# Decoder trunk step on one core: second-half down product in groups of two, three and three tiles, with small sums moved from GpSimd to VectorE

**Profiler page.** How to read it: one execution, slowest core, us unless ns; L and a number is a source line. 1 busy time by engine, 2 the same in 40 slices (tenths; PEclk the granted TensorE clock), 3 DMA queues, 4 the chain that set the end, 5 groups by cost and what they waited for, 6 DMA issues and landing times. The chain is left out here.

```text
span 2150.0 us, 34508 instructions
## 1 busy us (share of the span) xinstructions
PE 1960.2 (91%) x13738; PEld 1810.6 (84%) x13738; DVE 1281.6 (60%) x2240; ACT 862.0 (40%) x1737; POOL 476.6 (22%) x454
## 2 busy tenths in 40 slices
PE   6999999976888877998899999899999999899997
PEld 5999999966666653665799989899999999799896
DVE  6988864466888872314232357766666665344755
ACT  4332333455666761212222245433333333333544
POOL 2434322213655562222011124300000000000100
PEclk8999999985999997999999999999999999999999
DMA  6455531101000006454533324222222224622223
GB/s 209 129 183 158 172 125 42 40 6 40 1 1 20 1 1 235 141 158 131 159 87 93 87 83 138 70 70 85 84 72 80 76 85 159 213 88 74 82 87 95
DMA packets 209742, 207.60 MB, mean 97 GB/s; under 512 B 22678, under 2 KB 177788, under 8 KB 204271
## 3 DMA queue, kind: packets, MB, share of 16 engines
q1 hardware_dynamic: 197023, 155.32, 24.0%
q0 software_dynamic: 7104, 39.46, 5.4%
q10 hardware_dynamic: 5456, 10.62, 1.5%
HBM read 171.09 MB, written 38.43 MB: 97 GB/s over the span
## 5 line engine op out<-in xcount | busy, mean ns | idle before, releaser
L3417 PE MATMUL banks<-mixed_parts,ffn_w_h 128*128 128x264 f32 x2464 | 402.0, 284 | 0.0
L3417 PEld LDWEIGHTS banks<-mixed_parts,ffn_w_h 128*128 128x128 f32 x2464 | 342.9, 189 | 0.0
L3417 PE MATMUL banks<-mixed_parts,ffn_w_l 128*128 128x264 f32 x1232 | 253.6, 285 | 6.6 <-ACT kept_p L3032 4.2
L3433 PE MATMUL banks<-mixed_parts,ffn_w_h 128*128 128x264 f32 x1408 | 234.7, 290 | 0.0
L3433 PEld LDWEIGHTS banks<-mixed_parts,ffn_w_h 128*128 128x128 f32 x1408 | 201.0, 194 | 0.0
L3417 PEld LDWEIGHTS banks<-mixed_parts,ffn_w_l 128*128 128x128 f32 x1232 | 193.3, 189 | 7.3 <-issue 4.4
L2893 POOL TENSOR_TENSOR x_square_sums<-x_square_sums,x_square 128x528 f32<-128x528 f32 x21 | 30.0, 1428 | 635.1 <-ACT x_square L2970 635.0
L3433 PE MATMUL banks<-mixed_parts,ffn_w_l 128*128 128x264 f32 x704 | 149.2, 294 | 22.4 <-DVE mixed_parts L3189 12.8
L3189 DVE TENSOR_TENSOR mixed_parts<-mixed,mixed_parts 128x528 fp32r<-128x528 f32 x110 | 77.7, 708 | 124.0 <-ACT mixed_parts L3016 123.7
L89 PE MATMUL banks<-fm_hT_h,fm_w_l 128*128 128x352 f32 x648 | 147.7, 336 | 0.6 <-DVE hT_l L918 0.6
L680 POOL TENSOR_TENSOR fm_w_l<-fm_raw,fm_w_h 128x512 fp32r<-128x512 f32 x54 | 95.0, 1760 | 223.3 <-ACT fm_w_h L754 223.1
(11 more groups left out here) (538 smaller groups left out, 4372.8 us busy)
## 6 DMA issues: line engine op xcount, KB each, us to landing
ffn_raw<-in_w_ffn_in_dram SPq DMA_DIRECT2D x44, 512.0 KB, 5.2
act_copy<-ffn_act_rows SPq DMA_DIRECT2D x44, 264.0 KB, 2.2
mixed<-act_copy SPq DMA_DIRECT2D x44, 264.0 KB, 5.7
fm_raw<-in_w_in_dram SPq DMA_DIRECT2D x44, 256.0 KB, 3.1
ffn_down_raw<-in_w_ffn_out_dram SPq DMA_DIRECT2D x10, 1024.0 KB, 5.3
early_w_raw<-in_w_in_dram SPq DMA_DIRECT2D x32, 256.0 KB, 2.9
merge_raw<-in_w_in_dram SPq DMA_DIRECT2D x32, 256.0 KB, 2.9
merge_raw<-in_w_o_dram SPq DMA_DIRECT2D x32, 256.0 KB, 2.9
```

The lines of the kernel that those rows point to most:

```text
L3417: mm = pe.matmul(ps[:, bank + h, 0:HC], w[:, kt, :], m.mix_r[m.cell(h, kt)][:, m.MIX[name], part, :], start=(fresh and kt == 0 and j == 0) ...
L3433: mm = pe.matmul(ps[:, 2 * j + c, 0:HC], w[g % NSLOT][:, j, :], x[:, c, :], start=(kt == 0 and n3 == 0), stop=(kt == FT - 1 and n3 == 2))
```

**Old kernel.**

| what | value |
|---|---|
| median of 3 runs | 2149.1 us (2146.46 to 2156.3) |
| the profiled execution's own time | 2151.72 us, its span 2150.0 us, mean granted TensorE clock 0.958 |
| TensorE matmul (PE) busy | 1960.2 us, 91% |
| VectorE (DVE) busy | 1281.6 us, 60% |
| ScalarE (ACT) busy | 862.0 us, 40% |
| GpSimd (POOL) busy | 476.6 us, 22% |
| down product, `L3433` | first matmul starts at 1831.5 us, last at 2129.6 us |

**Task.**

```python
gm = jax.nn.sigmoid(g_mrg)
y = gm[..., :D_MODEL] * (h_a @ w_a) + gm[..., D_MODEL:] * (o_b @ w_b)   # merge
x = x + y @ w_o                                                         # output product
gate, up = jnp.split(rmsnorm(x, g_ffn) @ w_ffn_in, 2, axis=-1)
x = x + (jax.nn.silu(gate) * up) @ w_ffn_out                            # down product
return rmsnorm(x, norm_final)
```

**Modification.** The down product's second half takes groups of 2, 3 and 3 output tiles instead of 3, 3 and 2. The ring of down activations has three places instead of two. SyncE issues the loads of down weights and of activations in another order. VectorE adds a finished group to `x1` ahead of the next activation's split. The additions of the merge, of the squares and of the first weight sums go from GpSimd to VectorE; the first two `x` row loads get a buffer of their own and are issued at the stage's start; the first half's merged rows get their low part in a place of its own, so that seven of its eight splits stand before the last merge tile's end. ScalarE's first copies out of the banks (`keep`) in the feed-forward stand ahead of the last mixing copies. The time table of normalising (every second granule instead of each) and turning (from granule 35 instead of 29) moves. The cut diff:

```diff
+    NACT = 3
-        y_at = [(k.AT_OFF, k.QK_OFF, k.QK_OFF), ...
+        y_at = [(k.AT_OFF, k.QK_OFF + half, k.QK_OFF), ...
-        self.x_rows = k.at("x_rows", off + 8448, [P, 2, 5, P])
+        self.x_rows = [k.at(f"x_rows{i}", at, [P, 2, 5, P]) for i, at in enumerate((first_half + cell, off + 8448))]
-        ring_cells = [("p6", 6), ("p6", 7), ("p3", 0), ("p3", 1)]
+        ring_cells = [("p6", 6), ("p6", 7), ("p3", 0), ("p3", 1), ("p4", 0), ("p4", 1)]
-        for hf, groups in enumerate((((0, 1, 2, 3), (4, 5, 6, 7)), ((0, 1, 2), (3, 4, 5), (6, 7)))):
+        for hf, groups in enumerate((((0, 1, 2, 3), (4, 5, 6, 7)), ((0, 1), (2, 3, 4), (5, 6, 7)))):
-    D_SQUARE, D_TOTAL, D_ROOT, D_NORM, D_TURN, TURN_STEP = 2, 13, 14, 18, 29, 5
+    D_SQUARE, D_TOTAL, D_ROOT, D_NORM, D_TURN, TURN_STEP = 2, 13, 14, 18, 35, 5
...  sync
                 if n == FT + 1:
-                    for i in range(4):
-                        act_load(i)
+                    act_load(0)
+                    act_load(1)
                 ffn_load(n)
-                if 2 <= n <= FT + 1:
+                if 2 <= n <= FT:
                     for c in (1, 0):
                         store(n - 2, c)
                 if n == FT + 1:
+                    act_load(2)
+                    store(LAST, 1)
+                if n == FT + 2:
+                    store(LAST, 0)
+                    act_load(3)
                     act_load(4)
-                    for i in range(5, 8):
-                        act_load(i)
                     sp.dma_start(m.g_final[:], ...
+                if FT + 3 <= n < FT + 6:
+                    act_load(n - FT + 2)
...  gpsimd: only the x row loads stay
-            for f in range(KD):
-                pool.wait_ge(m.s_mul, 2 * (f + 1))
-                for hf in range(2):
-                    y = m.y[hf][:, f, :]
-                    pool.tensor_tensor(m.two(y), m.two(y), m.tmp[:, 2 * hf:2 * hf + 2, :], ALU.add).then_inc(m.s_y, 1)
...
+                if po == 2:
+                    pool.wait_ge(m.s_y, 2 * KD)
...
-            for po in range(2 * KD):
-                rows(po + 2)
-                if po:
-                    add_square(po - 1)
-            pool.wait_ge(m.s_l, NBK)
-            for i in range(4):
-                if i == 3:
-                    pool.wait_ge(m.s_used, NBK)
-                m.weight_sum(pool, 0, i)
-            add_square(2 * KD - 1)
-            for kd in range(KD):
-                add_square(2 * KD + kd)
+            for po in range(2 * KD):
+                rows(po)
...  scalar
-                act.wait_ge(m.s_fused, m.granule_done[NIN + a - 2] if a >= 2 else m.slot_at[LAST, "p3", 1])
-                act.copy(m.a_ring[a % 2][0], src).then_inc(m.s_ah, 1)
+                if a >= m.NACT:
+                    act.wait_ge(m.s_fused, m.granule_done[NIN + a - m.NACT])
+                else:
+                    act.wait_ge(m.s_fused, m.slot_at[LAST, "p3" if a < 2 else "p4", 1])
+                act.copy(m.a_ring[a % m.NACT][0], src).then_inc(m.s_ah, 1)
...
-            mixed_high(KD - 1, 1, KB - 1, slice(0, 2))
-            granule_high(3)
-            mixed_high(KD, 1, KB - 1, slice(2, 7))
-            square_tile(2 * KD - 1)
...  (in the slot loop, behind keep)
+                if s == 1:
+                    granule_high(3)
+                    mixed_high(KD - 1, 1, KB - 1, slice(0, 2))
+                if s == 2:
+                    mixed_high(KD, 1, KB - 1, slice(2, 7))
+                if s == 3:
+                    square_tile(2 * KD - 1)
...  vector, merge
+                if n == NM - 1:
+                    for kd in range(KD - 1):
+                        split_operand(m.y[0], m.y_h[0], m.y_l[0], kd, MH + HG + kd)
...
+                    if part:
+                        dve.wait_ge(m.s_mul, 2 * (f + 1))
+                        for hf in range(2):
+                            y = m.two(m.y[hf][:, f, :])
+                            dve.tensor_tensor(y, y, m.tmp[:, 2 * hf:2 * hf + 2, :], ALU.add).then_inc(m.s_y, 1)
...  vector, output product
                 if po == 2 * KD - 1:
+                    dve.wait_ge(m.s_l, NBK)
+                    m.weight_sum(dve, 0, 0)
+                    m.weight_sum(dve, 0, 1)
                     granule_low(0)
+                    m.weight_sum(dve, 0, 2)
                     granule_low(1)
+                if po:
+                    add_square(po - 1)
...  vector, down product
-                granule_low(g + AHEAD)
-                act_lower(g - NIN + 2)
...
                 if kt == FT - 1:
                     for j, fo in enumerate(grp):
                         if j < len(grp) - 1:
                             n_dn += 1
                             dve.wait_ge(m.s_dn, n_dn)
                         else:
+                            granule_low(g + AHEAD)
                             dve.wait_ge(m.s_fused, m.granule_done[g])
                         x = m.two(m.half(k.x1[:, fo, :], hf))
                         dve.tensor_tensor(x, x, m.pair(2 * j), ALU.add).then_inc(m.s_x2, 1)
+                else:
+                    granule_low(g + AHEAD)
+                act_lower(g - NIN + m.NACT)
+                if D_SQUARE < d <= D_SQUARE + KD:
+                    add_square(2 * KD + d - D_SQUARE - 1)
...  mean(2), rstd(2) as before; the normalising at every second granule
```

More of the change, by code:

```diff
@@ L2573, in __init__ @@
         assert M + 8 * cell <= k.TOP
-        y_at = [(k.AT_OFF, k.QK_OFF, k.QK_OFF), (W + 26624, k.TOP - half, W + 26624 + half)]
-        assert y_at[1][2] + half == M + cell and M + cell <= k.AT_OFF and k.QK_OFF + half <= first_half
+        y_at = [(k.AT_OFF, k.QK_OFF + half, k.QK_OFF), (W + 26624, k.TOP - half, W + 26624 + half)]
+        assert y_at[1][2] + half == M + cell and M + cell <= k.AT_OFF and k.QK_OFF + 2 * half <= first_half + cell
         self.y_h = [k.at(f"y_h{i}", y_at[i][0], [P, KD, HT], F32R) for i in range(2)]
@@ L2619, in __init__ @@
                            (0, FT - 1, FT, "p6", FT - 17), (1, 0, 6, "p3", 2), (1, 6, 14, "p7", 0), (1, 14, FT, "p2", 0)]
-        ring_cells = [("p6", 6), ("p6", 7), ("p3", 0), ("p3", 1)]
-        self.a_ring = [[self.mix_r[c][:, self.MIX[name]] for name, c in ring_cells[2 * i:2 * i + 2]] for i in range(2)]
+        ring_cells = [("p6", 6), ("p6", 7), ("p3", 0), ("p3", 1), ("p4", 0), ("p4", 1)]
+        self.a_ring = [[self.mix_r[c][:, self.MIX[name]] for name, c in ring_cells[2 * i:2 * i + 2]]
+                       for i in range(self.NACT)]
         blocks = []
@@ L2682, in __init__ @@
         self.s_fraw = [k.sem(f"ffn_raw_full{i}") for i in range(self.FRAW)]
-        self.s_sum = [k.sem("ffn_first_w_sums_ready"), k.sem("ffn_w_sums_ready")]
+        self.s_sum = k.sem("ffn_w_sums_ready")
         self.s_fh, self.s_fl, self.s_fused = k.sem("ffn_w_h_ready"), k.sem("ffn_w_l_ready"), k.sem("ffn_slot_done")
@@ L2738, in wait_weights @@
         if kind == "in" and self.ORDER[i] in self.SUMS:
-            eng.wait_ge(self.s_sum[f > 0], 4 * max(f - 1, 0) + self.SUMS[self.ORDER[i]] + 1)
+            eng.wait_ge(self.s_sum, 4 * f + self.SUMS[self.ORDER[i]] + 1)
     def act_column(self, hf, kt):
@@ L2756, in weight_sum @@
         if i in (1, 2):
-            eng.wait_ge(self.s_sum[f > 0], 4 * max(f - 1, 0) + i)
+            eng.wait_ge(self.s_sum, 4 * f + i)
         out, a, b, op = ((s[0], a21, a22, ALU.add), (s[1], s[0][:], a11, ALU.subtract), (s[2], a12, s[1][:], ALU.subtract),
                          (s[3], a11, a21, ALU.subtract))[i]
-        eng.tensor_tensor(out[:], a, b, op).then_inc(self.s_sum[f > 0], 1)
+        eng.tensor_tensor(out[:], a, b, op).then_inc(self.s_sum, 1)
 def stage_back(k):
@@ L2850, in _ @@
                 if n == FT + 1:
+                    act_load(2)
[3 more added lines that the diff above has]
+                    act_load(3)
                     act_load(4)
-                    for i in range(5, 8):
-                        act_load(i)
                     sp.dma_start(m.g_final[:], k.norm_final.rearrange("(k p) -> p k", p=P)).then_inc(m.s_gfin, 16)
+                if FT + 3 <= n < FT + 6:
+                    act_load(n - FT + 2)
         @block.gpsimd
         def _(pool):
-            for f in range(KD):
-                pool.wait_ge(m.s_mul, 2 * (f + 1))
-                for hf in range(2):
-                    y = m.y[hf][:, f, :]
-                    pool.tensor_tensor(m.two(y), m.two(y), m.tmp[:, 2 * hf:2 * hf + 2, :], ALU.add).then_inc(m.s_y, 1)
-            pool.wait_ge(m.s_y, 2 * KD)
-            pool.wait_ge(m.s_used, NM)
             xp = k.x_prompt[0]
@@ L2872, in rows @@
                 cols = slice(f * P, (f + 1) * P)
-                dst, full = m.x_rows[:, po % 2], m.s_x[po % 2]
+                dst, full = m.x_rows[po >= 2][:, po % 2], m.s_x[po % 2]
+                if po == 2:
+                    pool.wait_ge(m.s_y, 2 * KD)
                 if po >= 2:
@@ L2982, in weighted @@
                 act.wait_ge(m.s_x1, po + 1)
```

(57 more changed lines are left out.)

**Estimate beforehand.** From the merge on TensorE was taken to bound the kernel, idle only at joints; 22.5 us of waits plus 8 us of clock minus 6 us of new waits gave about 24 us less: 2125 us, between 2113 and 2139.

**Effect.** Run time went down by 1.4%.

| | before | after |
|---|---|---|
| median | 2148.2 us (4 runs) | 2120.0 us (4 runs, 2114.3 to 2120.6) |
| ratio after to before, 95% interval | | 0.9856 [0.9825, 0.9886] |
| span of the profiled execution | 2150.0 us | 2118.6 us |
| TensorE / VectorE / GpSimd busy | 1960.2 / 1281.6 / 476.6 us | 1950.6 / 1279.7 / 414.9 us |

The account below looks back on a forecast made before the run.

Parts of the forecast that it names:

- Group ends: Down product's four group changes: VectorE splits before adding; three ring places and adds first remove nearly all 9.2 us.
- The 8.4 us wait in the down product: Down product: ScalarE held by third weight load behind 23 activation loads; issuing it first removes the 8.4 us wait.
- The two waits at the start of the output product and of the feed-forward: Early splits of merged rows take about 2.5 of 3.2 us, ScalarE's early keep about 2.5 of 4.2 us.
- The clock: Over all these joints: granted clock comes back, estimated 8 us; one stretch lost 3.5 us of 50.
- The group of two tiles: Down product's first 22 two-tile granules (33 us) take 36 us of extra work; 6 us of new waits charged.
- The feared side, 29 us of additions on VectorE's path: 41 additions delay TensorE in output product and group of two, 8.4 us stay: about 2160 us; slower 0.04.

**Why the forecast of about 24 us less held, and what was mis-sized in it.**

The measured outcome, 28 us less, has one main cause: TensorE, which bounds the back of the kernel, no longer stands still at the joints between its stages and groups, and no longer restarts slowly after them. From the merge to the end of the down product its idle time fell from 35.9 to 16.7 us, and the same matmuls took 16.1 us less at the higher granted clock. Undoing parts one at a time shows which: putting VectorE's adds behind its splits at the group ends costs 12.0 us in the down product, the old order of loads 7.2 us, the old order of ScalarE's copies at the start of the feed-forward 4.3 us, and the additions back on GpSimd 4 us. The feed-forward's gain of 7.4 us is covered by this. Two gains are not: with the groups left as they were, at 3, 3 and 2 tiles, the down product got 30.0 us shorter (298.3 to 268.3 us), and the two parts above make 19.2 us of that; and merge and output product got 8.3 us shorter together, of which 1.0 us came back with the additions. The rest belongs to parts that were not undone alone (the third ring place, the time table, the early splits of the merged rows, the buffer of the first `x` rows) or to parts acting together.

- **Group ends: right in cause and size.** The forecast was that VectorE splits the next activation ahead of adding the finished tiles, and so makes TensorE wait about 2.3 us four times, 9.2 us. With that order alone put back, four waits came back, 9.4 us in all. Three ring places without the new order did not help; the new order with two places was not run.
- **The 8.4 us wait in the down product: right that it goes, half right why.** The forecast named the third weight load, queued behind 23 activation loads. With that queue put back ScalarE waited 10.84 us for the load again, but TensorE only 4.9 us. The other 3.4 us stayed away with the old queue; the third ring place, which let TensorE run 2.5 us further before it stopped, accounts for most of that, by the trace.
- **The two waits at the start of the output product and of the feed-forward: too small.** Of 3.2 and 4.2 us the forecast took 2.5 us each. Both went whole. For the second, ScalarE's order accounts for 2.6 us of wait (it returned with the old order). With the additions back on GpSimd a wait of 2.0 us for the last `x1`, the sum of the output product and `x`, stood there, against 0.6 us. The early splits at the output product were not undone alone; that their wait is gone is read from the trace only.
- **The clock: the largest error, half its size.** The forecast put 8 us for matmuls that run slowly after a wait; they were 16.1 us. The stretch of 50 us that it took this from would have given the right size: 3.5 us lost to a granted clock of 0.93, beside 4.9 us of idle time, makes 16 us over the 22.5 us of waits that were to go. In the trace of before, after TensorE had idled 8.4 us, pairs of matmuls start 0.44 us apart for four microseconds and then 0.24 us apart, at a granted clock of 0.50 and 0.98: the lower and the higher of the clock's two levels, 1.2 and 2.4 GHz. Most waits of about 2 us were followed by such stretches too: behind each of the four group-end waits of the kernel before (2.1 to 2.8 us) the granted clock was 0.56 to 0.61 over some four microseconds, and with these waits put back 7.4 us of idle time came with 4.6 us of slower matmuls. Not every wait was: behind the last of the four put back the granted clock was 1.00, and behind the 1.9 us wait at the start of the down product in the kernel before, and the four of 1.2 us in the changed kernel's group of two, matmuls started 0.12 us apart.
- **The group of two tiles: right that it costs, mechanism wrong for the larger part, too cheap.** The forecast charged 6 us for new waits because VectorE had 36 us of work in 33 us of matmuls. TensorE idled 11.3 us there. Most of that was not VectorE's load, for VectorE stood idle too: the square's single buffer tied ScalarE and VectorE into a loop of 2.93 us per granule, against about 1.5 us of matmuls. Moving the addition of the square ahead of the splits, the same work, made the down product 7.6 us shorter. What then stayed was 2.6 us of wait behind VectorE's reciprocal, which is the load that the forecast meant, and 1.3 us at the group's end. Going back to groups of 3, 3 and 2 made the down product 10.4 us shorter (2105.2 us for the whole kernel in the median, with one run of four at 2120.0 us). So by the traces the regrouping that names the change is a loss; the rest of the change pays for it.
- **The feared side, 29 us of additions on VectorE's path, did not come.** From the merge to the end of the down product VectorE's busy time went from 605.7 to 603.0 us although 41 additions of 0.7 us were added to it. GpSimd's additions had cost VectorE about as much in slower instructions.

That the sum came out near the result is partly luck. The forecast was 22.5 us of waits and 8 us of clock taken away and 6 us added, 24.5 us; in the four stages where the change acts the traces show 35.3 us. Without the regrouping it would have been about 45.7 us by these lengths, against 30.5 us forecast, and the regrouping cost 10.4 us, against 6 us: two errors that partly cancel. The rest of the way down to 28 us has nothing to do with the forecast: the profiled execution of the changed kernel was 3.9 us longer outside these stages, and the two profiled executions lie 3 us further apart than the medians.

**What to carry to other kernels.**

Look at what an in-order list puts ahead of the item that another engine waits for: at four group ends an add of 0.7 us, the one that TensorE waited for, stood behind a split that could not start yet, and that was worth 12 us. In a stage that TensorE bounds, price a wait above its own length where slower matmuls follow it, as they did here behind most waits of about 2 us (16.1 us less matmul time came with 19.2 us less idle time). When an addition moves between engines, follow the handshakes: with a single buffer between two engines, the whole turn counts, not the busy time of either.

**What the runs showed of the hardware.**

VectorE and GpSimd hold each other up, and the one that starts second waits. With the additions back on GpSimd, the 24 splits of output weights (VectorE's subtraction of 128x512, both operands in SBUF, the on-chip working memory) that met no GpSimd addition took 0.69 us on the mean; the five that began during one took 1.42 to 1.72 us, which makes the 834 ns on the mean that were measured there instead of 690 ns. Of the eight mixing subtractions of 128x264 on one line, six began during a GpSimd addition: 1278 ns on the mean instead of 433 ns. In the merge of that run, where VectorE's split began 0.16 us ahead of GpSimd's addition, the split took its usual 0.69 us and the addition 1.70 us; where it began 0.66 us behind, the split took 1.22 us and the addition 1.33 us, against 1.31 us for one that met nothing. VectorE's add of a bank into `x1`, with one operand in the banks, met a GpSimd addition only once in that run; it lay wholly within it and took 0.69 us, as the others did. The Trainium skill has a rule for this on the page "SBUF — State Buffer", section "Who interferes with whom": a VectorE instruction with two SBUF inputs contends with a GpSimd one that reads SBUF, and one with at most one SBUF input, outside the modes that use both ports, does not. The traces here agree, with the numbers above; for the second half of the rule that is one instruction.
